# How the halves of rotary pairs are exchanged in two attention mixers: by the DMA queue or by TensorE

**Profile.** The page is one execution under the profiler, slowest core; times in us unless marked ns, Lnnn a source line. Parts: engine busy times, 40 slices in busy tenths (PEclk is TensorE's granted clock), DMA queues, the critical chain, the costliest instruction groups (busy, mean ns, idle before and its releaser), DMA issues. The chain is left out here.

```text
span 2712.7 us, 42533 instructions
## 1 busy us (share of the span) xinstructions
PE 2524.5 (93%) x17674; PEld 1274.4 (47%) x17674; DVE 917.3 (34%) x2043; ACT 650.3 (24%) x1329; POOL 249.3 (9%) x241
## 2 busy tenths in 40 slices
PE   7999798999999989999999999997998999999986
PEld 3554685443344334445545444443356654444442
DVE  2656353412221121467653101013425663210004
ACT  4423673410001001233221111112333321111101
POOL 0100364300000000000100000001004110000001
PEclk9999898999999999999999999999999999999999
DMA  8314304879999983001489999996005159999996
GB/s 320 117 58 168 112 12 141 346 324 429 429 430 430 429 367 135 14 13 62 173 335 400 429 428 428 428 420 218 19 1 196 49 197 385 429 427 428 428 428 268
DMA packets 117170, 735.83 MB, mean 271 GB/s; under 512 B 28695, under 2 KB 32051, under 8 KB 77440
## 3 DMA queue, kind: packets, MB, share of 16 engines
q1 hardware_dynamic: 105808, 703.12, 63.2%
q0 software_dynamic: 7488, 29.10, 2.7%
q10 hardware_dynamic: 3696, 1.06, 0.2%
HBM read 708.31 MB, written 32.55 MB: 273 GB/s over the span
## 5 line engine op out<-in xcount | busy, mean ns | idle before, releaser
L2669 PE MATMUL bank<-ring,expert_in 128*64 128x512 f32 (+1 forms) x1840 | 445.2, 612 | 34.4 <-DMA ring<-in_moe_w_up_dram 17.9
L2669 PEld LDWEIGHTS bank<-ring,expert_in 128*64 128x64 f32 (+1 forms) x1840 | 140.7, 132 | 264.7 <-issue 264.4
L2687 PE MATMUL bank<-ring,hidden_T 128*64 128x512 f32 (+1 forms) x896 | 226.9, 595 | 6.0 <-ACT hidden_T L2545 2.7
L2396 DVE TENSOR_TENSOR hidden<-silu_gate,bank 128x512 f32<-128x512 f32 x32 | 33.8, 1057 | 547.0 <-PE bank L2669 451.2
L1971 PE MATMUL bank<-ring,expert_in 128*64 128x512 f32 x768 | 169.7, 598 | 4.7 <-DMA ring<-in_w_gate_dram 4.7
L2640 PE MATMUL bank<-onehot,x_part 128*128 128x128 bf16 x2880 | 170.5, 219 | 0.0
L2640 PEld LDWEIGHTS bank<-onehot,x_part 128*128 128x128 bf16 x2880 | 163.4, 98 | 1.9 <-issue 1.6
L2669 PE MATMUL bank<-home,expert_in 128*64 128x512 f32 (+1 forms) x320 | 115.4, 603 | 11.7 <-DMA ring<-in_moe_w_up_dram 11.5
L2687 PEld LDWEIGHTS bank<-ring,hidden_T 128*64 128x64 f32 (+1 forms) x896 | 67.1, 129 | 106.0 <-issue 100.2
L3701 PE MATMUL bank<-x_cols,ring 128*128 128x512 f32 x256 | 112.5, 593 | 1.3 <-PEq L223 1.3
L693 PE MATMUL bank<-home,ring 128*128 128x512 f32 (+1 forms) x320 | 111.7, 508 | 1.8 <-PEq L223 1.8
(11 more groups left out here) (724 smaller groups left out, 3960.9 us busy)
## 6 DMA issues: line engine op xcount, KB each, us to landing
ring<-in_moe_w_gate_dram SPq DMA_DIRECT2D x48, 2048.0 KB, 24.3
ring<-in_moe_w_down_dram SPq DMA_DIRECT2D x44, 2048.0 KB, 27.7
ring<-in_moe_w_up_dram SPq DMA_DIRECT2D x42, 2048.0 KB, 27.0
ring<-in_w_gate_dram SPq DMA_DIRECT2D x24, 2048.0 KB, 23.0
ring<-in_w_up_dram SPq DMA_DIRECT2D x24, 2048.0 KB, 20.9
ring<-in_w_down_dram SPq DMA_DIRECT2D x24, 2048.0 KB, 26.4
ring<-in_w_mod_dram SPq DMA_DIRECT2D x12, 2048.0 KB, 10.8
home<-in_moe_w_gate_dram SPq DMA_DIRECT2D x8, 2048.0 KB, 17.9
```

The lines of the kernel that those rows point to most:

```text
L2669: mm = pe.matmul(B[2 + 2 * part][rows, :], xe[:, c, rows], ws[e](c), start=(c == 0), stop=(c == NC - 1))
L2687: mm = pe.matmul(B[6 + b][rows, :], hT[:, c, rows], ws[e](c)[:, b * COLS:(b + 1) * COLS], start=(c == 0), stop=(c == NF - 1))
```

**Old kernel.**

| what | value |
| --- | --- |
| time, median of 3 runs | 2708.69 us (2708.4 to 2712.72) |
| the profiled execution's span | 2712.7 us |
| TensorE matmul busy | 2524.5 us, 93% |
| VectorE busy | 917.3 us, 34% |
| ScalarE busy | 650.3 us, 24% |
| GpSimd busy | 249.3 us, 9% |
| SyncE's DMA queue | 703.12 MB, 63.2% of the time of 16 engines |
| HBM traffic | 273 GB/s over the span |

**Task.**

```
def _rotary(x, rot_dim, theta):                  # x: (b, heads, t, d)
    half = rot_dim // 2
    ang = pos[:, None] * inv[None, :]
    cos, sin = jnp.cos(ang), jnp.sin(ang)
    x1, x2 = x[..., :half], x[..., half:rot_dim]
    rot = concatenate([x1 * cos - x2 * sin, x2 * cos + x1 * sin], -1)
    return concatenate([rot, x[..., rot_dim:]], -1)

# differential attention: 4 heads of two halves of 64 features, the first 16 of each half rotate
q1, q2 = pair(dq); k1, k2 = pair(dk)
# MLA: 4 heads of 64 + 32 features, the last 32 rotate; k_rope is one head that all share
q = concatenate([qh[..., :64], _rotary(qh[..., 64:], 32, theta)], -1)
k = concatenate([k_nope, broadcast(_rotary(krope[:, None], 32, theta))], -1)
```

**Change tried.** The permutation matrices, the swap products and their banks are gone. SyncE's queue copies the partner rows inside SBUF instead, from the kept group to a second buffer, four copies of 8 rows for each group in the first mixer and two copies of 16 rows for each head in the second. Each row has 512 numbers, 2 KB. The copies of two consecutive groups use two buffers and two semaphores; a group's copies also wait until the group two before it is rotated. The sine table now holds the signs. In the first mixer VectorE clears the buffer at the start, since only the rotating rows are copied. In the second, the shared key is rotated before the gates of the linear attention and no longer after them.

```
@@ rotary_tables
-    swapped_by_copy = rot == head
-    pair = np.zeros((head * repeat, P))
...
-        sin[a] = -sin[b] if swapped_by_copy else sin[b]
-        for r in range(repeat):
-            o = r * head
-            pair[o + b, o + a] = -1.0
-            pair[o + a, o + b] = 1.0
-    out = np.zeros((P, 2 * T + P), np.float32)
+        sin[a] = -sin[b]
+    out = np.zeros((P, 2 * T), np.float32)
...
@@ even_mixer, sync
                 m.load_until(sp, wrg + 1)
+                sp.wait_ge(parts_cleared, 1)
+                for k in range(8):
+                    x, s = (dq, dk)[k % 2][:, k // 2, :], part[:, k % 2, :]
+                    sp.wait_ge(kept, k + 1)
+                    if k >= 2:
+                        sp.wait_ge(rotated, k - 1)
+                    for o in (0, HALF):
+                        for to, at in ((0, 8), (8, 0)):
+                            sp.dma_start(s[o + to:o + to + 8, :], x[o + at:o + at + 8, :]).then_inc(swapped[k % 2], 16)
                 sp.wait_ge(m.weights_used, base + 8)
                 sp.dma_start(tabR, rot["retention"]).then_inc(turn_here, 16)
@@ even_mixer, tensor
-                def swap(k):
...
-                    pe.matmul(B[4 + k % 2][:, :], tabD[:, 2 * T:], (dq, dk)[k % 2][:, k // 2, :], start=True, stop=True).then_inc(swapped, 1)
...
                 for g in range(8):
                     by_columns(g, (wdq, wdk)[g % 2], g // 2)
-                    if g:
-                        swap(g - 1)
                 for s in range(UNITS):
...
-                    if s == 0:
-                        swap(7)
                     turn_probs(s)
@@ even_mixer, vector, rotate_pairs
-                    dve.wait_ge(swapped, k + 1)
+                    dve.wait_ge(swapped[k % 2], 64 * (k // 2 + 1))
...
-                    ro.then(dve.tensor_tensor(s, B[4 + k % 2][:, :], tabD[:, T:2 * T], ALU.mult))
+                    ro.then(dve.tensor_tensor(s, s, tabD[:, T:2 * T], ALU.mult))
                     ro.then(dve.tensor_tensor(x, x, tabD[:, 0:T], ALU.mult))
                     dve.tensor_tensor(x, x, s, ALU.add).then_inc(rotated, 1)
...
+                dve.memset(part[:, :, :], 0.0).then_inc(parts_cleared, 1)
                 make_lambda()
@@ odd_front, sync
                 m.load_until(sp, queries + 1)
+                for k in range(1 + HEADS):
+                    x = qT[:, k - 1, :] if k else krope
+                    if k:
+                        sp.wait_ge(kept, LATENT_AT + 2 * k - 1)
+                    else:
+                        sp.wait_ge(rope_kept, 1)
+                    if k >= 2:
+                        sp.wait_ge(rotated, k - 1)
+                    for to, at_row in ((NOPE, NOPE + ROPE // 2), (NOPE + ROPE // 2, NOPE)):
+                        sp.dma_start(e[to:to + ROPE // 2, k % 2, :], x[at_row:at_row + ROPE // 2, :]).then_inc(swapped[k % 2], 16)
@@ odd_front, tensor
-                def swap(x, k):
-                    pe.matmul(B[2 + k % 2][rope, :], tab[rope, 2 * T + NOPE:2 * T + QK], x, start=True, stop=True).then_inc(swapped, 1)
...
-                pe.wait_ge(table_here, 16)
-                swap(krope[rope, :], 0)
-                pe.wait_ge(kept, LATENT_AT + 2 * HEADS)
-                swap(qT[rope, 0, :], 1)
                 by_columns(LATENT_AT + LAT, gates, (0, P), 3 * P, P)
-                for h in range(1, HEADS):
-                    pe.wait_ge(rotated, h)
-                    swap(qT[rope, h, :], h + 1)
                 pe.wait_ge(rotated, 1 + HEADS)
                 pe.wait_ge(spread, HEADS)
@@ odd_front, vector
-                    ro.then(dve.tensor_tensor(s, B[2 + k % 2][rope, :], tab[rope, T:2 * T], ALU.mult))
+                    ro.then(dve.tensor_tensor(s, s, tab[rope, T:2 * T], ALU.mult))
...
+                dve.wait_ge(table_here, 16)
+                rotate_rope(krope[rope, :], 0)
                 for t in range(NT):
                     dve.wait_ge(gated, t + 1)
...
-                dve.wait_ge(table_here, 16)
-                rotate_rope(krope[rope, :], 0)
                 for h in range(HEADS):
                     rotate_rope(qT[rope, h, :], h + 1)
```

More of the change, by code:

```diff
@@ L97, in rotary_tables @@
         sin[b] = np.sin(ang[i])
-        sin[a] = -sin[b] if swapped_by_copy else sin[b]
-        for r in range(repeat):
-            o = r * head
-            pair[o + b, o + a] = -1.0
-            pair[o + a, o + b] = 1.0
-    out = np.zeros((P, 2 * T + P), np.float32)
+        sin[a] = -sin[b]
+    out = np.zeros((P, 2 * T), np.float32)
     out[:head * repeat, :T] = np.tile(cos, (repeat, 1))
     out[:head * repeat, T:2 * T] = np.tile(sin, (repeat, 1))
-    out[:head * repeat, 2 * T:] = pair
     return out
@@ L3634, in even_mixer @@
     sq = cut_of(wdq, 3 * T, T).rearrange("p (t f) -> p t f", t=NT)
-    tabR = cut_of(wdk, 0, 2 * T + P)
+    tabR = cut_of(wdk, 0, 2 * T)
     dt = cut_of(wrq, 0, NT * T).rearrange("p (j t) -> p j t", j=NT)
@@ L3643, in even_mixer @@
         rq, rk, dk = (sb(n, [P, HEADS, T]) for n in ("ret_q", "ret_k", "diff_k"))
-        tabD = sb("rotary", [P, 2 * T + P])
+        tabD = sb("rotary", [P, 2 * T])
         part = sb("rotary_parts", [P, 2, T])
@@ L3656, in even_mixer @@
         kept = sem("kept")
-        swapped, rot_order, rotated, lam_order, dots_ready, dots_exped, lam_ready, la_exp = sem(
-            "pairs_swapped", "rotary_order", "rotated", "lambda_order", "dots_ready", "dots_exped", "lambda_ready", "la_exp")
+        swapped = sem("pairs_swapped_even", "pairs_swapped_odd")
+        parts_cleared, rot_order, rotated, lam_order, dots_ready, dots_exped, lam_ready, la_exp = sem(
+            "rotary_parts_cleared", "rotary_order", "rotated", "lambda_order", "dots_ready", "dots_exped", "lambda_ready", "la_exp")
         (scored, max_order, max_ready, exp_ready, prob_order, probs_ready) = sem(
@@ L3710, in by_rows @@
                     mm.then_inc(m.weights_used, 1)
-                def swap(k):
-                    if k == 0:
-                        pe.wait_ge(table_here, 16)
-                    pe.wait_ge(kept, k + 1)
-                    if k >= 2:
-                        pe.wait_ge(rotated, k - 1)
-                    pe.matmul(B[4 + k % 2][:, :], tabD[:, 2 * T:], (dq, dk)[k % 2][:, k // 2, :], start=True, stop=True).then_inc(swapped, 1)
                 def scores(u):
@@ L4478, in odd_front @@
     at += HEADS * (NOPE + VW)
-    tab = rest[:, at:at + 2 * T + P]
-    at += 2 * T + P
+    tab = rest[:, at:at + 2 * T]
+    at += 2 * T
     pT = rest[:, at:at + 2 * T].rearrange("p (u t) -> p u t", u=2)
@@ L4502, in odd_front @@
         gated, gate_order, gate_split, gate_act, gates_done = sem("gate_products", "gate_order", "gate_split", "gate_act", "log_gates_done")
-        made, swapped, rot_order, rotated, spread = sem("latent_products", "pairs_swapped", "rotary_order", "rotated", "rope_spread")
+        made, rope_kept, rot_order, rotated, spread = sem("latent_products", "rope_kept", "rotary_order", "rotated", "rope_spread")
+        swapped = sem("pairs_swapped_even", "pairs_swapped_odd")
         (scored, max_order, max_ready, exp_ready, prob_order, probs_ready) = sem(
@@ L4667, in keep_rope @@
                     act.wait_ge(m.weights_used, base + g + 1)
-                    act.activation(krope[rope, :], B[job % 2][rope, :], ACT.Copy)
+                    act.activation(krope[rope, :], B[job % 2][rope, :], ACT.Copy).then_inc(rope_kept, 1)
                 def keep_latent(j, dst, size):
@@ L4746, in rotate_rope @@
                     s = e[rope, k % 2, :]
-                    dve.wait_ge(swapped, k + 1)
+                    dve.wait_ge(swapped[k % 2], 32 * (k // 2 + 1))
                     if k:
                         dve.wait_ge(rotated, k)
-                    ro.then(dve.tensor_tensor(s, B[2 + k % 2][rope, :], tab[rope, T:2 * T], ALU.mult))
+                    ro.then(dve.tensor_tensor(s, s, tab[rope, T:2 * T], ALU.mult))
                     ro.then(dve.tensor_tensor(x, x, tab[rope, 0:T], ALU.mult))
```

**After the run.** Run time went down by 0.64%.

| what | before | after |
| --- | --- | --- |
| time, median of 4 runs | 2708.98 us (2708.40 to 2712.72) | 2690.61 us (2684.79 to 2696.26) |
| ratio of the times | | 0.9936, 95% interval 0.9916 to 0.9957 |
| the profiled execution's span | 2712.7 us | 2691.8 us |

The kernel is faster by about 18 us (2708.98 - 2690.61 = 18.4; by the interval 11.6 to 22.8 us). Single runs of one kernel scatter by 10 us and more, so the stages tell more than the totals. After the change the profiled run took 2693.69 us at a span of 2691.8 us, 1.9 us less; so the span of 2712.7 us before is not certain to be that of the run that took 2712.72 us.

What follows compares the result with a forecast made beforehand. The prediction took TensorE to bound both changed stages. Its terms, 6.9 us (first mixer) + 9.5 us (second front) - 1.2 us (shared key), summed to 15.2 us gained: 2693.5 us predicted, range 2689 to 2702 us.

Steps and rivals of the forecast that it cites:

- First mixer, forecast 6.9 us: First mixer: all eight swaps of 0.86 us leave TensorE's unbroken stream, gaining 6.9 us if the copies keep up.
- The copies keep up: First mixer: first rotation slips some 20 us, VectorE has 26 us to catch up; copies land within 3.6 us.
- Second front, forecast 9.5 us for swaps and waits: Second mixer's front, first swap to first score: 9.5 of 16.6 us are swaps and waits for VectorE, and go.
- Shared key ahead of the gates, forecast 1.2 us lost: Second mixer's front: three VectorE operations, 2.1 us in all, partly delay ScalarE, then TensorE; 1.2 us lost.
- the sum: Both mixers' terms together: 6.9 + 9.5 - 1.2 = 15.2 us gained.
- The expert stages give nothing back: Expert stages: weights load when the mixers free buffers, so these stages move forward too and give nothing back.
- The way to slower that the forecast named: Both mixers: copies land after 11 us or more, scores wait some 24 and 10 us, near 2728 us; slower 0.05.

**Why the prediction was right in direction and range, and short by one term.**

The main cause of the measured gain is that TensorE, which is the busy engine in both mixers, lost thirteen swap products and the waits that hung on them, and with the waits a spell at half clock. The traces put 6.4 us of it in the first mixer (stage length 265.28 to 258.90 us) and 12.2 us in the second mixer's front (45.0 to 32.7 us from the first latent product to the second unit's scores). The sum is 18.6 us; the runs give 18.4 us by medians. With an interval from 11.6 to 22.8 us, which holds the forecast 15.2 us too, so close an agreement is partly luck, and the halves changed alone gained 3.9 and 10.5 us by medians, 14.4 us together. What the forecast missed is read from the stages and not from the whole time.

- **First mixer, forecast 6.9 us: right in mechanism, 0.5 us too much.** The forecast took eight swaps of 0.86 us. Seven of them, 6.0 us, went in full ahead of the first scores. The eighth, in the first unit of the scores, had also covered a wait of TensorE for ScalarE's copy of the transposed weights, 0.40 us, which stands open now.
- **"The copies keep up": right, but with less room than was said.** The first rotation slipped by 16.2 us, for which the forecast had some 20. The forecast measured VectorE's room by the start of the scores: 26 us. What the order of VectorE's work asks is that seven rotations are done before it turns to the first maxima. They ended at 1104.52 us, 2.3 us ahead of that need. A group's four copies took 4.0 us from their first issue to VectorE's start, not the 3.6 us that the forecast took from one load's landing, since each of the four kept SyncE busy for over 0.6 us.
- **Second front, forecast 9.5 us for swaps and waits: right.** From the first latent product to the first score it fell from 32.35 to 23.26 us, 9.1 us, and that is net of the 0.65 us of the next point: 9.7 us without it.
- **Shared key ahead of the gates, forecast 1.2 us lost: half of it.** TensorE's wait ahead of the first latent key rose from 0.46 to 1.11 us. With that rotation alone put back behind the gates the wait was 0.46 us again. So it costs 0.65 us; the rest of VectorE's delay fell into time in which ScalarE was still busy with its copy of the last group and a table load.
- **The step that failed: the sum counted idle time at its length only.** It took the swaps and waits as 9.5 us, and nothing for what the waits did to TensorE's clock. The kernel before idled 1.4 us ahead of its last swap and 2.9 us behind it. Within that swap the clock fell to the lower of its two levels, 1.2 GHz, and stayed there for about 10 us, through the first scores and part of the next group. That made 12.6 us of a stretch that takes 9.5 at 2.4 GHz: 3.2 us that the sum did not have. The other misses nearly cancel: 0.5 us too much for the first mixer, 0.2 too little for the swaps and waits, 0.55 too much for the shared key. Together they lead from 15.2 us to the 18.6 of the traces. With four unused products put into those waits of the kernel before, and nothing else changed, the clock stayed at 1.00 and the stretch took 9.57 us, while the scores started no sooner. Which of the two waits does how much is not shown, as they were filled together. The Trainium skill, page "TensorE: Matmul & The Clock Gate", Part 1, states that the activity gate knows just these two levels and that it is how busy the array has been that sets them; by that rule the filled waits should keep the clock, and the trace agrees (0.76, 0.50, 0.72 in windows of 5 us before, 1.00 in all of them when filled).
- **How much is the copying itself.** With the five swaps left on TensorE but made earlier, among the latent products, the front took 37.0 us in place of 45.0, so 8.0 of the 12.2 us come from moving the swaps and rotations off the way to the scores. The copies add 4.3 us. That is 4.96 us for five swaps, by the way from the first latent product to the first score (27.56 us with early swaps, 22.60 with copies and the shared key rotated behind the gates), less the 0.65 us that the early rotation of the shared key costs. In the first mixer no wait was there to remove, and all of the gain is the copying.
- **"The expert stages give nothing back": not contradicted, and not settled to the microsecond.** With the first mixer alone changed the kernel took 2701.69 us against 2705.62, less than the 6.4 us that its trace shows in that mixer, though the interval holds both. From the end of the first mixer to the second mixer's square sums the traces give 587.4, 589.2, 589.2 and 589.9 us for the kernels with the old first mixer, and 586.4, 590.2 and 590.4 us for those with the new one. One thing that differs is how long the clock stays low behind the routing of the tokens: a full 5 us window at 0.50 in the two longest, 0.72 in the kernel before, 1.00 in the shortest. It is not the only one, since at 0.71 the stretch took 587.4 us as well as 589.9. Whether the new order makes the longer spell likelier, three traces can't say.

The way to slower that the forecast named, copies landing after 11 us or more, did not happen: on an idle queue the copies of the shared key landed 1.9 to 2.0 us after issue, and only the first group's copies took longer, 15.2 us from their first issue to VectorE's start, behind weight loads and where VectorE had time.

**What to carry to other kernels.**

Where a busy TensorE does small data movement for another engine's sake, a DMA queue that is idle in that stretch can do it, here at the price of 0.65 us for an operation that had to move forward, if the engine that needs the result has a few microseconds of room for each item and the first item may be late. Ask first what mere order would give: here two thirds of the second front's gain came without any copying. And price a wait of TensorE by the clock of the stretch behind it as well as by its own length; two waits of 1.4 and 2.9 us cost 4.3 us here directly and 3.2 us more in the work that followed, and the clock had fallen before the longer one began.

**What the runs showed of the hardware that was not expected.**

VectorE slowed down while GpSimd copied the shared key to the four heads. After the change this fell on the first gate operations; VectorE's timeline, with GpSimd's copies of the same trace behind it:

```profile
1913.22 0.69 DVE L4772 TENSOR_TENSOR log_gates<-bank,gate_b 128x512 f32<-128x512 f32 x1
1913.95 0.75 DVE L4773 TENSOR_SCALAR gate_abs<-log_gates 128x512 f32<-128x512 f32 x1
1914.73 0.97 DVE L4774 TENSOR_TENSOR gate_abs<-gate_abs,log_gates 128x512 f32<-128x512 f32 x1
1915.74 0.72 DVE L4776 TENSOR_SCALAR log_gates<-log_gates 128x512 f32<-128x512 f32 x1
```

```profile
1913.26 2.92 POOL L4728 COPY ring<-k_rope 32x512 f32<-32x512 f32 x4 [42.03 <-DVE k_rope L4745]
```

The same operations take 0.43, 0.69 and 0.43 us when GpSimd rests; the first, which reads a PSUM bank, kept its 0.69. With the key rotated late the slow operations moved with the copies, to a rotation at 1.11 and 0.98 us in place of 0.68. The Trainium skill, page "SBUF — State Buffer", section "Who interferes with whom", states that a VectorE instruction with at most one SBUF input, outside the two-port modes, does not contend with GpSimd; the row that reads the bank agrees. The operations at 0.75 and 0.72 us have one SBUF input too and did slow down; whether they run in such a mode no run here shows.

The clock also fell where TensorE was busy throughout, ahead of the latents, and not by the same amount in every run: from the square sums to the first latent product the same products took 27.10 us in two kernels' traces, about 28.8 in four and 30.45 in one, among them kernels whose code up to there is the same. In windows of 5 us, all of them with TensorE 100% busy, the clock was 1.00 throughout in the kernel before (27.10 us), fell to 0.86 and 0.80 in the changed one (28.75 us) and to 0.78 and 0.54 in the longest. What brings it down there is open. The page "TensorE: Matmul & The Clock Gate" of the Trainium skill, Part 1, states that the count of slow matmuls at a kernel's start varies from run to run of one kernel; here, in the middle of the kernel, the slow stretch varied too. Differences of 2 us are therefore better read from the rows of a stretch than from totals.
